# The causal mask of the forgetting attention moves from TensorE matmuls to VectorE additions in PSUM, and its scores run two units ahead

## The chip, the core and the metric

The kernel runs on one NeuronCore of a Trainium2 chip. The metric is the time of one execution on the device, in microseconds; less is better.

## The reference, cut to what matters

The program is a chain of three mixer blocks on 1024 tokens of 1024 features, and an MLP. The third block is a "forgetting" attention over 1040 positions (16 meta tokens and the 1024 tokens), 8 heads of 64, causal, with a decay that is added to the scores:

```
q, k, v, f_logit, b_gate, c_gate, u = split(xn @ w_in)
cum   = cumsum(log_sigmoid(f_logit + b_f))           # per head, over positions
s     = q @ k.T / sqrt(64) + cum[q] - cum[k]
s     = where(key position <= query position, s, -1e30)
y     = softmax(s) @ v
```

The output of the attention then goes through a norm per head, an output projection (with a convolution branch), an MLP of 4096 hidden features and a last norm. All inputs and the output are float32.

## The kernel before, in words

Everything is laid out with features on partitions and tokens in the free dimension. Every large matmul is split into three float32r products of high and low parts (L798), and GpSimd (POOL) makes the low parts of the weights. Each engine has its own instruction stream, written out by hand, and the streams meet at semaphores; there is no planner.

**The attention of the third block.** `unit2` cuts the work into 80 units, 10 for each of 8 heads. A unit is one or three tiles of 128 keys by up to 512 queries; keys are on partitions, so that a scores tile comes out already turned for the product with the values. Head by head, units s=0,1,2 serve the first 512 queries (widths 512, 400, and 272+144+16) and units 3 to 9 the second 512 (five of 512, one of 400, and one of 272+144+16). Below, a unit is called by its number n from 0 to 79, or by s = n mod 20 within a pair of heads (a "block" c of 20 units: c = 0 to 3). A mask is needed only where a tile crosses the diagonal: in s = 0, 1, 2, 7, 8, 9 of the first head and 10, 11, 12, 17, 18, 19 of the second; a unit with three tiles needs three of them (widths 128, 128, 16), the others one (112 or 128 wide). That is 80 masks in 48 units.

**TensorE's order** is `attention2` (L1235): in step n it runs the scores of unit n+1, then, where there is one, a tile of the search for row maxima (`max_tile`, called T below), in the last such step of a head a small transpose of the maxima (`max_turn`), and the values product of unit n (`values`, V below). `head_norm` follows two steps after each half of a head. The scores of unit n (`scores`, S below, L1182) go to PSUM bank 0, 1 or 5 by n mod 3, and wait until the exponential of unit n-3 has read that bank. Each tile is two accumulating matmuls (L1197 and L1198) and, on the diagonal, a third one in bfloat16 that adds -1e30 above it (L1202).

**ScalarE's order** (L1785 on): in step n the exponential of unit n (`weights_of`, L1756), and in given steps the squares of a finished half (L1763), the high parts of the next pair's keys and queries (s = 3, 4; L1737, L1742), the square roots of the last pair's norms (s = 5, L1767, which needs another activation table) and the high parts of the maxima (L1748).

**VectorE's order** (L2384 on): in step n `output2` and `norms` (copies out of PSUM, L2352 and L2360), the reciprocals of the last pair (`inverse`, s = 6 to 9, L2366), `scaled` (s = 10, L2371), `heads_lo` (s = 12, L2376), `conv_lo` (n = 6 to 9, L2380), the reduction of the maxima tile of that step (`max_part`, L2316), `max_lo` (L2326), and the low parts of the next keys and queries (s = 4, 5; L2302, L2306). The tiles of the row maxima have one place in PSUM (two in the first two heads), so `max_tile` waits for the `max_part` before it. They run in steps s = 8 to 15 for the first head of the next pair and 17 to 24 (that is, s = 0 to 4 of the next block) for its second head.

**SyncE's queue** (L612 on) brings the keys, queries and rows of a head: `slots`, `extended` (for the next pair) and `max_rows`, which writes the two rows of maxima (L579 to L583) that the scores of that head need. The first scores of a head (n mod 10 = 0) wait for both (L1190, L1191).

Of the kernel before, what the change touches and what calls it, by code (L numbers as in the profile page):

```python
# [28 lines left out]
P = 128  # L29
# [143 lines left out]
def build(nc, x, meta, weights, gains, taps, pool_w, pool_scale, conv_w, b_f, sinks, final_g, out):  # L173
    with ExitStack() as ctx:
# [26 lines left out]
        RBM = fixed("RBM", [P, L])  # L201
        RB = RBM[:, META:]
        IDENT = fixed("IDENT", [P, P])
        GROUPS = fixed("GROUPS", [P, P])
        IDENTB = fixed("IDENTB", [P, P], BF16)
        MASKB = fixed("MASKB", [P, P], BF16)
# [64 lines left out]
        VX = at("VX", [P, NB + 1, 4, 3 * HD], o_x)  # L271
        SQ2 = [at(f"SQ2_{n}", [P, HALF], o_xh + 43008 + 2048 * n) for n in range(2)]
        PT2 = [at(f"PT2_{n}", [P, HALF], o) for n, o in enumerate((o_xh + 47104, o_s[0] + 8704, o_s[0] + 10752))]
        HN = at("HN", [P, 2, HD], o_dist + 512)
        YH = at("YH", [P, 4, L], area + 16896, F32R)
        YL = at("YL", [P, 4, S], area + 33536, F32R)
# [126 lines left out]
        v2_taken = sem("v2_taken")  # L403
        s2_full = sem("s2_full")
        p2_ready = sem("p2_ready")
        pv_done = sem("pv_done")
        o2_sq = sem("o2_sq")
        o2_taken = sem("o2_taken")
# [27 lines left out]
        def unit2(n):  # L436

            h, r = divmod(n, PER_HEAD)
            half, i = (0, r) if r < len(UNITS2[0]) else (1, r - len(UNITS2[0]))
            at_col, tiles = 0, []  # L440
            for j in UNITS2[half][i]:
                q0 = max(half * HALF, P * j - META)
                w = (half + 1) * HALF - q0
                tiles.append((j, q0, at_col, w))
                at_col += w
            return h, half, tiles, at_col, i == 0, i == len(UNITS2[half]) - 1

        def half_end(m):

# [187 lines left out]
        def _(pool):  # L637
# [107 lines left out]
            for p in range(P_END):  # L745
                high(p)
                if p >= 1:
                    low(p - 1)
                for n, q in enumerate(ADDS):
                    if q == p:  # L750
                        add_tap(n)
                for b in BUILT.get(p, ()):
                    diagonals(b)
                if p == P_REST + 5:
                    pool.wait_ge(x_kept, 16 * KD)
                    g.memset(VX[:, :, :, HD:2 * HD], 1.0).then_inc(vx_init, 1)
                    pool.wait_ge(vx_init, 1)
                    for n in range(2):
                        own = slice(HD * n, HD * (n + 1))
                        other = slice(HD * (1 - n), HD * (2 - n))  # L760
                        init(g.memset(HN[own, n, :], 1.0 / HD))
                        init(g.memset(HN[other, n, :], EPS_B / HD))
                if p == P_REST + 9:
                    pool.wait_ge(cum_kept, 32)
                    init_extended(0)
                    init(ones_and_zeros(QM[0], 0))
                    initialized(1)
                if p == P_OUT2 + 1:
                    pool.wait_ge(psum_full, USE[C_OUT2])
                    init_slot(0)  # L770
                    initialized(2)
                    init_slot(1)
                    initialized(3)
                    init_extended(1)
                    initialized(4)
# [4 lines left out]
        def _(pe):  # L780
# [401 lines left out]
            def scores(n):  # L1182
# [11 lines left out]
                for j, q0, a, w in tiles:  # L1194
                    dst = bank((0, 1, 5)[n % 3])[:, a:a + w]
                    keys = slice(P * j, P * (j + 1))
                    nc.tensor.matmul(dst, KK[e][:, keys], QQ[e][:, q0:q0 + w], start=True, stop=False)  # L1197
                    m = nc.tensor.matmul(dst, KE[r][e][:, keys], QM[e][:, q0:q0 + w], start=False, stop=True)  # L1198
                    x = q0 - (P * j - META)
                    if x < P:  # L1200
                        y = min(P, x + w)
                        m = nc.tensor.matmul(dst[:, 0:y - x], MASKB[:], IDENTB[:, x:y], start=False, stop=True,  # L1202
                                             skip_group_check=True)
                m.then_inc(s2_full, 1)

            def values(n):
# [28 lines left out]
            def attention2():  # L1235

                scores(0)
                ended = {half_end(m_): m_ for m_ in range(2 * HEADS)}
                for n in range(NU):
                    if n + 1 < NU:  # L1240
                        scores(n + 1)
                    if n in MAXES:
                        max_tile(*MAXES[n])
                    if n in TURNS:
                        max_turn(TURNS[n])
                    values(n)
                    if n - 2 in ended:
                        head_norm(ended[n - 2])
# [137 lines left out]
        def _(act):  # L1386
# [363 lines left out]
            def weights_of(n):  # L1750

                h, half, tiles, width, first, last = unit2(n)
                act.wait_ge(s2_full, n + 1)
                if n >= 3:
                    act.wait_ge(pv_done, n - 2)
                nc.scalar.activation(PT2[n % 3][:, 0:width], bank((0, 1, 5)[n % 3])[:, 0:width], ACT.Exp,  # L1756
# [84 lines left out]
        def _(dve):  # L1841
# [536 lines left out]
            def conv_lo(c):  # L2378
                dve.wait_ge(cv_hi, c + 1)
                v.tensor_tensor(CVL[:, c, META:], CU[:, c, META:], CVH[:, c, :].bitcast(F32),  # L2380
                                ALU.subtract).then_inc(cv_split, 1)

            ended = {half_end(m) + 1: m for m in range(2 * HEADS)}
            for n in range(NU):  # L2384
                if n in ended:
                    output2(ended[n])
                if n - 2 in ended:
# [156 lines left out]
```

## Time and profile before

| | us |
|---|---|
| median of 3 runs | 2213.11 (2212.69 to 2214.77) |
| the profiled execution | 2215.7 |
| its span in the profile | 2213.9 |
| the attention stage in it (first scores to last values) | 1214.92 to about 1383.2 |
| TensorE busy over the span | 2138.0 (97%) |
| VectorE, ScalarE, GpSimd busy | 1112.1, 498.0, 761.2 |

Times in the rows below are microseconds from the start of the span, or nanoseconds where marked as the mean of one instruction. PE is TensorE's matmuls, PEld its weight loads, DVE is VectorE, ACT ScalarE, POOL GpSimd, SPq SyncE's queue. The ends of matmuls are modelled, so a matmul's record may overlap the next. The attention stage takes 8% of the span.

### The profile page before, as it was taken

To read this page: it belongs to the slowest core of one execution; us is meant where nothing else is said; L and a number is where in the kernel's file an instruction comes from. 1 tells how busy PE (TensorE), PEld (TensorE's weight loads), DVE (VectorE), ACT (ScalarE), POOL (GpSimd) and SP (SyncE) were. 2 spreads that over 40 slices of the span, in tenths; PEclk is the share of its full clock that TensorE was granted. 3 is DMA by queue.
4 is the path that set the end of the run, shared out by engine and by line. 5 is a ranking of instruction groups with operands and counts; after the bars stand their busy time and mean duration, and the time that the engine had idled before them with its cause. 6 is when DMAs were issued, how large, how long until landed. Compare 5 with 4: busy or idle time off the path is not lost.

```text
span 2213.9 us, 24021 instructions
## 1 busy us (share of the span) xinstructions
PE 2138.0 (97%) x9720; PEld 1669.2 (75%) x9720; DVE 1112.1 (50%) x1447; ACT 498.0 (22%) x816; POOL 761.2 (34%) x605
## 2 busy tenths in 40 slices
PE   7999999999998998989998999999999999999997
PEld 6887877776876767777886555777888888888886
DVE  6136563679998888250563575352322323313223
ACT  3003553321224413220211544211110100101102
POOL 3221115567765863444333000222222222222220
PEclk9999999999999999999999999999999999999999
DMA  4432016544444523437224441422222222222222
GB/s 177 139 116 69 33 57 243 174 146 152 171 162 134 170 89 130 152 135 245 95 78 131 96 96 25 152 96 76 95 95 95 95 95 95 95 95 95 95 95 105
DMA packets 71085, 259.85 MB, mean 117 GB/s; under 512 B 8960, under 2 KB 9216, under 8 KB 70208
## 3 DMA queue, kind: packets, MB, share of 16 engines
q1 hardware_dynamic: 40064, 148.69, 21.1%
q0 software_dynamic: 29808, 108.54, 13.8%
q8 instruction: 77, 1.26, 0.2%
q10 hardware_dynamic: 1104, 1.10, 0.2%
q14 instruction: 32, 0.26, 0.0%
HBM read 230.80 MB, written 12.65 MB: 110 GB/s over the span
## 4 chain that ended last, share of the span: by engine, by line
PE 61%; issue 25%; POOL 7%; DVE 4%; DMA 1%; ACT 1%; POOLq 0%; DVEq 0%; ACTq 0%
PE PS L798 57%; POOL WL L685 5%; DVE PS L2079 3%; PE PS L1052 2%; POOL WH L678 1%; DMA WH<-weights 1%; DVE OT L2475 0%; PE PS L907 0%; PE PS L1261 0%; PE PS L899 0%; ACT SQH L1522 0%; PE PS L1150 0%; DVE XLM L1849 0%; ACT VX L1706 0%; DVE PS L1864 0%
## 5 line engine op out<-in xcount | busy, mean ns | idle before, releaser
L798 PE MATMUL PS<-XHM,WH 128*128 128x512 f32 (+1 forms) x1976 | 691.4, 391 | 31.2 <-DVE XLM L1855 15.4
L798 PE MATMUL PS<-XLM,WH 128*128 128x512 f32 (+1 forms) x1976 | 673.8, 382 | 0.0
L798 PE MATMUL PS<-XHM,WL 128*128 128x512 f32 (+1 forms) x1976 | 671.0, 381 | 0.0
L678 POOL DMA_DIRECT2D WH<-weights x207 | 119.5, 578 | 1327.8 <-PE PS L798 1306.6
L685 POOL TENSOR_TENSOR WL<-WRAW,WH 128x1024 fp32r<-128x1024 f32 x207 | 502.5, 2428 | 27.4 <-DMA WH<-weights 23.2
L798 PEld LDWEIGHTS PS<-XHM,WH 128*128 128x128 f32 x1976 | 368.8, 190 | 125.7 <-issue 25.5
L798 PEld LDWEIGHTS PS<-XLM,WH 128*128 128x128 f32 x1976 | 376.3, 190 | 79.9 <-issue 3.3
L798 PEld LDWEIGHTS PS<-XHM,WL 128*128 128x128 f32 x1976 | 375.5, 190 | 75.5
L2079 DVE SCALAR_TENSOR_TENSOR PS<-G,TAPW,PS 128x512 f32<-128x512 f32 x348 | 262.7, 755 | 11.7
L2453 DVE TENSOR_TENSOR X<-X,PS 128x1024 f32<-128x1024 f32 x64 | 78.2, 1221 | 243.5 <-PE PS L798 243.5
L2443 DVE SCALAR_TENSOR_TENSOR TM<-PS,RBM 128x1024 f32<-128x1024 f32 x32 | 39.1, 1225 | 246.2 <-PE PS L798 246.2
L798 PE MATMUL PS<-AL,WH 128*128 128x512 f32 x512 | 159.5, 393 | 0.0
L798 PE MATMUL PS<-AH,WH 128*128 128x512 f32 x512 | 158.7, 391 | 0.0
L798 PE MATMUL PS<-AH,WL 128*128 128x512 f32 x512 | 158.2, 390 | 0.0
L1817 ACT ACTIVATE TM<-TM 128x1024 f32<-128x1024 f32 x32 | 33.9, 1060 | 550.2 <-DVE TM L2443 550.2
L798 PEld LDWEIGHTS PS<-AH,WL 128*128 128x128 f32 x512 | 96.1, 188 | 22.0
L798 PEld LDWEIGHTS PS<-AL,WH 128*128 128x128 f32 x512 | 96.2, 188 | 20.9
L798 PEld LDWEIGHTS PS<-AH,WH 128*128 128x128 f32 x512 | 96.2, 188 | 20.3
L1219 PE MATMUL PS<-PT,VX 128*128 128x512 f32 (+4 forms) x224 | 85.1, 481 | 2.9 <-ACT PT L1756 2.9
L740 POOL TENSOR_TENSOR RBM<-RBM,SQH 128x512 f32<-128x512 f32 x58 | 75.0, 1293 | 29.9 <-ACT SQH L1522 28.6
L2436 DVE TENSOR_TENSOR AL<-TM,AH 128x1024 fp32r<-128x1024 f32 x32 | 84.4, 2656 | 1.1 <-ACT AH L1819 1.1
L1864 DVE TENSOR_TENSOR PS<-PS,SQH 128x512 f32<-128x512 f32 x60 | 41.6, 695 | 64.8 <-ACT SQH L1409 63.9
(247 smaller groups left out, 2062.7 us busy)
## 6 DMA issues: line engine op xcount, KB each, us to landing
WRAW<-weights SPq DMA_DIRECT2D x207, 512.0 KB, 3.5
WH<-weights POOLq DMA_DIRECT2D x207, 512.0 KB, 4.5
XTOK<-x SPq DMA_DIRECT2D x8, 512.0 KB, 7.5
x_kept<-X SPq DMA_DIRECT2D x4, 1024.0 KB, 7.4
X<-x_kept SPq DMA_DIRECT2D x8, 512.0 KB, 5.6
x_kept<-X SPq DMA_DIRECT2D x8, 512.0 KB, 7.3
X<-x_kept SPq DMA_DIRECT2D x2, 2048.0 KB, 9.5
out<-OT SPq DMA_DIRECT2D x8, 512.0 KB, 2.6
```

Source lines behind the costliest of these rows:

```text
L678: g.dma_start(WH[:, u, :], weights[WORDER[p]]).then_inc(w_hi[u], 16)
L685: g.tensor_tensor(WL[:, u, :], WRAW[:, u, :], WH[:, u, :].bitcast(F32), ALU.subtract)\
L740: g.tensor_tensor(dst, SSUMH[1], SQH[:, 1, i % 2, :], ALU.add).then_inc(tap_added, 1)
L798: m = nc.tensor.matmul(dst[:, a:b], w, v[:, a:b], start=first and n == 0, stop=last and n == 2)
L1052: m = nc.tensor.matmul(bank(6), diagonal(b, i - TAP_BATCH[part]), G1[:, c, h * HALF + j:(h + 1) * HALF + j], start=i == 0, stop=i == TAPS - 1,
L1219: m = nc.tensor.matmul(o[:, q0 - half * HALF:q0 - half * HALF + w], VX[0:keys, j, c, HD * e:HD * e + P], PT2[n % 3][0:keys, a:a + w], star ...
L1817: nc.scalar.activation(TM[:, j % 2, :], TM[:, j % 2, :], ACT.Square).then_inc(a_sq, 1)
L1864: v.tensor_tensor(so_far if k < KD - 1 else SSUMH[h], so_far, SQH[:, h, k % 2, :], ALU.add).then_inc(h_added[h], 1)
L2079: then(v.scalar_tensor_tensor(out=acc, in0=src, scalar=tap, in1=acc, op0=ALU.mult, op1=ALU.add))
L2436: v.tensor_tensor(AL[:, g % 2, j, :], TM[:, j % 2, :], AH[:, g % 2, j, :].bitcast(F32), ALU.subtract).then_inc(a_split, 1)
L2443: v.scalar_tensor_tensor(out=TM[:, j % 2, :], in0=slot(use + j), scalar=0.0, in1=RB[:], op0=ALU.max, op1=ALU.mult).then_inc(evacuated, 1)
L2453: v.tensor_tensor(X[:, e, :], X[:, e, :], slot(use + e), ALU.add).then_inc(evacuated, 1)
```

## The change

The third matmul of a diagonal tile goes. In its place VectorE adds the mask in PSUM, with a float32 tile `MASKT` that lies where `GROUPS` was; GpSimd makes it in the step before it sets up the slots. The exponential of a masked unit waits for that addition. TensorE's scores now run two units ahead of the values instead of one. The additions stand at the head of each step on VectorE.

```diff
+        MASKT = at("MASKT", [P, P], o_groups)
...
+        def diagonal_columns(n):
+            h, half, tiles, width, first, last = unit2(n)
+            cols = []
+            for j, q0, a, w in tiles:
+                x = q0 - (P * j - META)
+                if x < P:
+                    cols.append((a, x, min(P, x + w)))
+            return cols
...
                 if p == P_OUT2 + 1:
+                    pool.wait_ge(yc_sum, 4)
+                    g.memset(MASKT[:], 0.0).then_inc(mask_init, 1)
+                    pool.wait_ge(mask_init, 1)
+                    g.affine_select(out=MASKT[:], in_=MASKT[:], compare_op=ALU.is_ge, fill=NEG, base=0,
+                                    pattern=[[1, P]], channel_multiplier=-1).then_inc(mask_init, 1)
                     pool.wait_ge(psum_full, USE[C_OUT2])
                     init_slot(0)
...
-                    x = q0 - (P * j - META)
-                    if x < P:
-                        y = min(P, x + w)
-                        m = nc.tensor.matmul(dst[:, 0:y - x], MASKB[:], IDENTB[:, x:y], start=False, stop=True,
-                                             skip_group_check=True)
...
                 scores(0)
+                scores(1)
                 for n in range(NU):
-                    if n + 1 < NU:
-                        scores(n + 1)
+                    if n + 2 < NU:
+                        scores(n + 2)
...
                 act.wait_ge(s2_full, n + 1)
+                if n in MASKED:
+                    act.wait_ge(s2_masked, MASKED[n])
...
+            def mask(n):
+                if n not in MASKED:
+                    return
+                dve.wait_ge(s2_full, n + 1)
+                for a, x, y in diagonal_columns(n):
+                    dst = bank((0, 1, 5)[n % 3])[:, a:a + y - x]
+                    ins = v.tensor_tensor(dst, dst, MASKT[:, x:y], ALU.add)
+                ins.then_inc(s2_masked, 1)
+
+            dve.wait_ge(mask_init, 2)
+            mask(0)
+            mask(1)
             for n in range(NU):
+                if n + 2 < NU:
+                    mask(n + 2)
                 if n in ended:
                     output2(ended[n])
```

## Rows read from the trace of the kernel before

**Rows 1.** The page, part 1: busy time, share and instructions of each engine.

```profile
PE 2138.0 (97%) x9720; PEld 1669.2 (75%) x9720; DVE 1112.1 (50%) x1447; ACT 498.0 (22%) x816; POOL 761.2 (34%) x605
```

**Rows 2.** Busy time by stretch: length, PE, PEld, DVE, ACT, POOL, clock, DMA share, GB/s.

```profile
1236.00:1257.00 21.00, 20.70 (x96) 11.86 (x95) 10.08 (x17) 6.97 (x13) 0.00 (x0) 1.00 0.25 52
...
1269.40:1282.50 13.10, 11.78 (x58) 7.29 (x57) 12.73 (x15) 6.98 (x12) 0.00 (x0) 1.00 0.74 154
...
1313.50:1326.60 13.10, 11.75 (x58) 7.30 (x57) 12.72 (x15) 6.98 (x12) 0.00 (x0) 1.00 0.74 154
```

**Rows 3.** The waits of the attention stage: who waited for whom, us, times, longest.

```profile
PE PS L1219 <- ACT PT L1756: 2.9, 4, 0.9
PE PS L1150 <- DVE SMALL L2316: 1.1, 4, 0.4
```

**Rows 4.** The timeline, values products of units 73, 74, 75, 76, 77 and 78.

```profile
1372.78 1.02 PE L1219 MATMUL PS<-PT,VX 128*128 128x512 f32 x2
...
1374.10 1.02 PE L1219 MATMUL PS<-PT,VX 128*128 128x512 f32 x2
...
1376.63 1.02 PE L1219 MATMUL PS<-PT,VX 128*128 128x512 f32 x2
...
1378.02 1.08 PE L1219 MATMUL PS<-PT,VX 128*128 128x512 f32 x2
...
1379.37 1.08 PE L1219 MATMUL PS<-PT,VX 128*128 128x512 f32 x2
...
1381.15 2.05 PE L1219 MATMUL PS<-PT,VX 128*128 128x400 f32 x8
```

**Rows 5.** VectorE's additions and subtractions with a PSUM operand, by shape: busy us, mean ns.

```profile
L1864 DVE TENSOR_TENSOR PS<-PS,SQH 128x512 f32<-128x512 f32 x60 | 41.6, 695 | 64.8 <-ACT SQH L1409 63.9
...
L1999 DVE TENSOR_TENSOR P<-PS,P 128x256 f32<-128x256 f32 x16 | 6.6, 413 | 0.0
...
L1971 DVE TENSOR_TENSOR SMALL<-SMALL,SINKS 128x4 f32<-128x4 f32 x16 | 2.6, 162 | 0.6
...
L2326 DVE TENSOR_TENSOR MXL<-PS,MXH 8x128 fp32r<-8x128 f32 x1 | 0.3, 269 | 0.0
```

**Rows 6.** The timeline of block 1, steps 26 to 31, VectorE, and TensorE's wait.

```profile
1272.52 4.96 DVE L2366 RECIPROCAL K<-K 128x256 f32<-128x256 f32 x3
...
1280.11 0.68 DVE L2352 COPY Q<-PS 64x512 f32<-64x512 f32 x1 [0.31 <-ACT SQ L1763]
...
1281.91 0.56 DVE L2316 TENSOR_REDUCE SMALL<-PS 128x1 f32<-128x400 f32 x1
...
1282.53 0.49 PE L1150 MATMUL PS<-KE,QE 128*128 128x512 f32 x1 [0.37 <-DVE SMALL L2316]
```

**Rows 7.** The timeline of block 1: squares, last exponentials after the tables, the values waiting.

```profile
1264.69 0.60 ACT L1763 ACTIVATE SQ<-PS 128x512 f32<-128x512 f32 x1 [0.72 <-PE PS L1219]
...
1272.17 1.08 ACT L1756 ACTIVATE PT<-PS 128x512 f32<-128x512 f32 x2
...
1272.82 1.13 PE L1219 MATMUL PS<-PT,VX 128*128 128x512 f32 x2 [0.88 <-ACT PT L1756]
```

**Rows 8.** The timeline before unit 40: the row of maxima leaves, values product 37.

```profile
1296.40 0.68 SPq L583 DMA_DIRECT2D QM<-MXL  x1
...
1296.75 1.10 PE L1219 MATMUL PS<-PT,VX 128*128 128x512 f32 x2
```

**Rows 9.** DMA traffic from 1295 to 1300, in 40 slices of 0.125 us.

```profile
GB/s 0 0 0 0 0 0 0 0 0 0 0 0 0 0 0 8 25 0 0 0 0 16 17 0 0 0 0 0 0 0 0 0 0 0 0 0 0 0 0 200
```

**Rows 10.** The timeline of block 0: convolution's low parts, a row of decays, the tile behind it.

```profile
1228.65 3.48 DVE L2380 TENSOR_TENSOR CVL<-G,CVH 128x1024 fp32r<-128x1024 f32 x3
...
1229.47 0.58 SPq L555 DMA_DIRECT2D KE<-cum_rows  x1
...
1232.87 0.33 PE L1150 MATMUL PS<-KE,QE 128*128 128x144 f32 x1 [0.84 <-DMA KE<-cum_rows]
```

**Rows 11.** The timeline of GpSimd ahead of the attention.

```profile
1204.84 0.20 POOL L709 MEMSET KK<- 128x112 f32 x1 [10.33 <-PE PS L798]
```

More of the change, by code:

```diff
@@ L203, in build @@
         IDENT = fixed("IDENT", [P, P])
+        o_groups = top[0]
         GROUPS = fixed("GROUPS", [P, P])
@@ L405, in build @@
         p2_ready = sem("p2_ready")
+        s2_masked = sem("s2_masked")
+        mask_init = sem("mask_init")
         pv_done = sem("pv_done")
@@ L446, in unit2 @@
             return h, half, tiles, at_col, i == 0, i == len(UNITS2[half]) - 1
+        def diagonal_columns(n):
[6 more added lines that the diff above has]
+            return cols
+        MASKED = {}
+        for n in range(NU):
+            if diagonal_columns(n):
+                MASKED[n] = len(MASKED) + 1
         def half_end(m):
```

## The prediction

> **What bounds the kernel now.** I read the page first: TensorE is busy for 97% of the span [rows 1], so the end is set by its stream nearly everywhere, and the change touches only the attention stage. Then the busy times by stretch, to see whether another engine bounds a part of the stage. In an ordinary stretch of 21 us VectorE is busy for 10.1 us. But in two stretches of 13.1 us, steps 25 to 31 of block 1 and the same steps of block 2, it is busy for 12.7, and TensorE for 11.8 [rows 2]. The timeline shows what is in them: reciprocals of 1.65 us each in steps 26 to 29, two copies, `scaled`, and the `max_part` of each step, and at their end TensorE stands 0.37 us at a T for the `max_part` before it [rows 6]. VectorE has one pause there, of 0.31 us. So: a TensorE-bound stage with two VectorE-bound islands. The list of waits says what else is to be won: TensorE's waits for exponentials are 2.9 us in all, for `max_part` 1.1 [rows 3].
>
> **TensorE's part of the change.** It loses 80 bfloat16 matmuls and their weight loads. Records overlap, so I price them by the distance from one values product to the next, late in block 3 where nothing else runs. V(73) with unmasked scores takes 1374.10 - 1372.78 = 1.32. V(75) with a 512-wide score and one mask takes 1.39: the mask costs 0.07. V(76) with 400-wide scores takes 1.35; 224 columns fewer at the full 2.4 GHz (clock 1.00 [rows 2]) would be 1.32 - 0.09 = 1.23: 0.12. V(77) with the three-tile unit takes 1.78 against 1.25 by columns, but its four narrow matmuls have weight loads that nothing hides, so its three masks cost between 3 x 0.07 = 0.21 and 0.53; I take 0.21, since the exposed loads stay [rows 4]. A group of three masked units is 0.40, there are 16: **6.4 us off TensorE's stream** (bounds 5.6 and 11.5).
>
> **VectorE's part.** Each mask is an addition on PSUM. Such operations take 695 ns at 512 columns and 413 at 256; the line through them gives 0.27 at 128, and the 8x128 subtraction, which reads PSUM, takes 0.269. 16 columns: 0.15, as a 4-column one in SBUF takes 0.162. Bounds for a wide one: 0.16 and 0.41 [rows 5]. I take 0.27, the row of the same width. The Trainium skill ("VectorE: DVE Perf Modes", the section on the trn2 errata) says that each small tile pays a fixed cost, and gives (N+151)/0.96 ns for a float32 addition, 0.29 us at 128 columns: by it the islands below would cost 0.2 us more each.
>
> **The islands.** A mask stands at the head of its step, ahead of the reciprocal and of the `max_part` that the next T waits for. Between step 25 and the T of step 31 fall the masks of units 27 to 32: eight wide ones and two of 16 columns, 8 x 0.27 + 2 x 0.15 = 2.46 us, on an engine that has 0.4 us free there. The pause of 0.31 stays in part, because the squares that it waits for come later too, and the mask of unit 32 must wait for scores that TensorE reaches late. So T(31) comes about 2.5 us later, in blocks 1 and 2 alike: **+5.0 us**, and TensorE's own savings in the islands buy nothing. Running the scores ahead does not cover this: what is late is not an exponential but the `max_part`, which has one place in PSUM.
>
> **Block 0.** There is no reciprocal there, but `conv_lo` in steps 6 to 9, three of them back to back, and T(8) waits 0.84 us for a row of decays [rows 10], which depends on the squares of unit 2, not on masks: what TensorE saves before it is lost. After it the 2.46 us of masks meet 1.1 us of free VectorE (from 1228.65 + 3.48 = 1232.1 to T(8)'s end at 1233.2), less 0.4 saved on TensorE after T(8): **+1.0 us**.
>
> **Block boundaries.** At each of three, two groups (0.8 us) come off TensorE. Against that, the scores of units 20, 40 and 60 are asked for one step earlier, and they need the row of maxima. For unit 40 it leaves at 1296.40, and TensorE would now want it when V(37) ends, at 1297.85 [rows 8]. Its packets pass from about 1297.6 to 1297.9 [rows 9]. When the semaphore comes no row shows; low end: with the last packet, no wait; high end: as for the row of decays, 3.4 us from issue to the matmul that waited [rows 10], 1299.8, a wait of 1.9. Its queue was full of large transfers, this one is empty, so I take 0.35. The Trainium skill ("DMA: Bandwidth & Descriptors", the anatomy of one DMA) has a fixed cost of about 2.0 us: 1298.4, a wait of 0.5; by it the sum is 0.5 us higher. In the first step of a block VectorE has to do three masks, a copy and a `max_part`; I give half a group, 0.2, for it. Left: 0.8 - 0.35 - 0.2 = 0.25, three times: **-0.75 us**. Units 30 and 50 start inside the islands, where such a wait is covered.
>
> **Block 3** has no T after step 64, so the masks between its reciprocals delay nothing that is due. It keeps 0.33 + 0.40 + 0.40 and 0.1 of the last wait: **-1.2 us**.
>
> **Two ahead.** TensorE waits 0.88 us at V(26), and likewise in blocks 2 and 3, for an exponential [rows 7]. It is late because ScalarE works without a pause from the squares (1264.69) over two table loads to 1272.17; the scores had long been there. The squares wait for V(22), which now also comes after one more S. So chain and TensorE's work shift alike: **0** (bounds 0 and -2.9). The bank of unit n+2 is free after the exponential of unit n-1, which V(n-1) has waited for anyway: no new wait. In the islands the exponentials wait behind VectorE's masks, with two steps of lead.
>
> **Edits at nothing.** GpSimd's two operations for `MASKT` wait for matmuls of the convolution's norm that are long done, and stand ahead of a wait of 10.33 us [rows 11], which hides them; without it they would put off the setting up of the slots by their own length, 0.2 us for the memset by the same row and a few tenths more for the select. SyncE issues the same DMAs in the same order; those that wait for a count of scores leave a step earlier, into queues that are idle then. Nothing after the stage changes but its start.
>
> **Sum.** 5.0 + 1.0 - 0.75 - 1.2 = +4.05 us. Against the profiled execution (2215.7, of which 1.8 lies outside the span) that is 2219.8; that execution was 2.6 above the median of 2213.11, so for the median I forecast **2217.2**. A measurement of this kernel can tell 0.2%, 4.4 us, from no change.
>
> **Rivals.**
> (B) *The islands are no bound.* If VectorE's additions overlap the tail of their neighbours or the T's have more slack than I read, the 6.4 us come off whole: 2206.7, and 2203.8 with the waits for exponentials. For it: VectorE is only half busy [rows 1]. Against it: 12.7 of 13.1 [rows 2] and a T that already waits. 17%.
> (C) *The row of maxima becomes the wait.* If it lands 3.4 us after issue, units 20, 40 and 60 stand 1.55 us longer each, and unit 10, whose rows leave behind the decays, as much again: 4 x 1.55 = 6.2, **2223.2**, slower. It decides from a landing about 1 us after the last packet. For it: rows 10. Against it: the packets pass 1.25 us after issue and the queue is empty. 15%.
> (D) *The look-ahead does not do what it says*, since the bank or the mask gates it, and the exponential waits behind a reciprocal in every step: the price is that of the islands, so it looks like the forecast, some 1 us worse. 5%.
>
> **How the numbers follow.** The forecast's case has 63%. Its own range comes from the mask's price: at 0.16 each, eight in each island and in block 0 cost 3 x 8 x 0.11 = 2.6 less, 2214.6; at 0.41, 3 x 8 x 0.14 = 3.4 more, 2220.6. A little over a third of this case (0.23) lies above +4.4, because 4.05 is close to it. Slower: 0.23 + 0.15 + 0.02 = 0.40. Faster: B without its weakest form, 0.15. Same: the rest, 0.45. For 8 in 10 the range takes in most of B and C: 2208.5 to 2222.
>
> **What would show it.** In the profile after: 80 additions of about 0.27 us; 16 groups gone from TensorE; VectorE without a pause over steps 25 to 31 and the T's of steps 29 to 31 waiting for `max_part` for 2 to 3 us in each of blocks 1 and 2; the wait for exponentials still at three times some 0.9; units 20, 40, 60 waiting a few tenths for a DMA. The distance from the first scores to the last values, now 168.3 us, becomes about 172. The forecast is wrong if TensorE's wait for `max_part` stays under 1.5 us in all (B), or if the first scores of a head wait over 1.5 us (C).

## The result, and the profile after

The changed kernel takes 2223.88 us (median of 5 runs, 2223.28 to 2226.28) against 2214.43 of the kernel before beside it: a ratio of 1.0044, 95% interval 1.0033 to 1.0055. It is slower by 9.5 us, which is above the forecast of 2217.2 and above the range. In the profiled executions the first scores start 2.0 us earlier than before (1212.91). I don't count that for the change: over the thirteen traces of this study that start lies between 1211.6 and 1214.9. What follows the last values takes the same time, 830.6 and 830.7 us. Between the two, from the first scores to the last values, stand 178.5 us instead of 168.3. All of the loss is in there, **10.26 us**.

The page of the changed kernel, part 1, answers to [rows 1]:

```profile
PE 2136.7 (96%) x9640; PEld 1666.7 (75%) x9640; DVE 1128.2 (51%) x1527; ACT 495.2 (22%) x816; POOL 760.2 (34%) x607
```

The 80 matmuls are gone and 80 VectorE instructions have come. The additions by shape, in the stretch of the attention (busy us, mean ns), beside [rows 5]:

```profile
L2412 DVE TENSOR_TENSOR PS<-PS,MASKT 128x128 f32<-128x128 f32 x48 | 12.6, 292 | 13.8 <-PE PS L1222 13.8
L2412 DVE TENSOR_TENSOR PS<-PS,MASKT 128x112 f32<-128x112 f32 x16 | 4.4, 277 | 22.2 <-PE PS L1222 22.2
L2412 DVE TENSOR_TENSOR PS<-PS,MASKT 128x16 f32<-128x16 f32 x16 | 2.7, 171 | 0.0
```

What TensorE waits for in the stage (1205 to 1400: who for whom, us, times, longest), beside [rows 3]; the 5.3 and one wait of 3.4 lie ahead of the first scores in both kernels:

```profile
PE PS L1189 <- DVE SMALL L2342: 6.2, 4, 3.4
PE PS L1174 <- DVE SMALL L2338: 5.8, 9, 1.6
PE PS L1238 <- ACT PT L1778: 5.8, 6, 1.7
PE PS L1221 <- DMA KK<-KL: 5.3, 1, 5.3
PE PS L1221 <- issue: 3.3, 4, 2.6
```

Four rows, four kinds of loss. The T's (L1174) wait 5.8 instead of 1.1, as forecast in kind. But the three transposes of the maxima (L1189) wait 0.95 each instead of 0.27, the values (L1238) wait twice in places that I had not looked at, and the scores of unit 10 (L1221) wait 2.6, which the profile puts down to no releaser ("issue"). By the code they wait for the head's keys and queries and for its row of maxima, which had left last, at 1231.39:

```profile
1234.09 0.47 PE L1221 MATMUL PS<-QQ,KK 128*128 128x512 f32 x1 [2.63 <-issue]
```

To see where the time goes, I took in each trace the start of the squares at the end of each half head, counted from the first scores, and summed the differences to the kernel before over five kinds of stretches. "Boundaries" are units 13 to 22, 33 to 42 and 53 to 62; "islands" are units 23 to 32 and 43 to 52, the two with reciprocals and maxima together.

| against before, us | start (to unit 2) | 3 to 12 | boundaries | islands | block 3, from 63 | stage |
|---|---|---|---|---|---|---|
| forecast | 0 | +1.0 | -0.75 | +5.0 | -1.2 | +4.05 |
| changed kernel | +2.30 | +1.94 | +2.00 | +3.97 | +0.05 | +10.26 |

The experiments below are read by the same table. There is one trace of each. From unit 13 on, stretches that an edit does not touch repeat within 0.03 us, unless the clock falls in one; the one exception is the boundary at unit 60 in the kernel with the mask last, 0.45 longer than its like. Ahead of that they do not: units 3 to 12 of two kernels that are alike there are +1.94 and +1.61, and the first column also holds a chance part, the time that TensorE takes to reach full clock.

### The profile page after: what moved, and what is told of

The parts are those of the page before. It is cut to its first block, busy times and chain, and to the rows that moved or that the text cites. A ratio compares the mean times of both kernels' runs of the same rounds, so it can differ in the third digit from the quotient of the medians.

```text
span 2222.1 us, 23948 instructions
## 1 busy us (share of the span) xinstructions
PE 2136.7 (96%) x9640; PEld 1666.7 (75%) x9640; DVE 1128.2 (51%) x1527; ACT 495.2 (22%) x816; POOL 760.2 (34%) x607
## 3 DMA queue, kind: packets, MB, share of 16 engines
q8 instruction: 76, 1.25, 0.2%
## 4 chain that ended last, share of the span: by engine, by line
PE 61%; issue 26%; POOL 7%; DVE 4%; ACT 1%; DMA 0%; POOLq 0%; DVEq 0%; ACTq 0%
PE PS L822 57%; POOL WL L704 5%; DVE PS L2101 3%; PE PS L1076 2%; POOL WH L697 1%; DVE OT L2512 0%; PE PS L931 0%; DMA WH<-weights 0%; PE PS L1281 0%; PE PS L923 0%; ACT SQH L1542 0%; PE PS L1174 0%; ACT VX L1726 0%; DVE PS L1886 0%; PE PS L1202 0%
## 5 line engine op out<-in xcount | busy, mean ns | idle before, releaser
L1238 PE MATMUL PS<-PT,VX 128*128 128x512 f32 (+4 forms) x224 | 86.7, 490 | 5.8 <-ACT PT L1778 5.8
```

The lines of the kernel that those rows point to most:

```text
L1238: m = nc.tensor.matmul(o[:, q0 - half * HALF:q0 - half * HALF + w], VX[0:keys, j, c, HD * e:HD * e + P], PT2[n % 3][0:keys, a:a + w], star ...
```

## The experiments

The theory after the result, P: the time is lost where VectorE's masks stand ahead of something due, and at the start. The rivals: L, that the look-ahead on TensorE costs it, and W, that VectorE's added work costs it wherever it stands. Eleven more kernels were run; each time below is the median of 5 or 11 executions, and the stage columns come from the one of them that was traced.

### Who masks, and how far ahead: a table of six

Masks on TensorE, on VectorE or nowhere; scores one or two units ahead. The kernel before and the changed one are two of the six.

**Only the look-ahead** (masks stay on TensorE):

```diff
                 scores(0)
+                scores(1)
...
-                    if n + 1 < NU:
-                        scores(n + 1)
+                    if n + 2 < NU:
+                        scores(n + 2)
```

> The kernel before with its masks on TensorE as they were; only the scores run two units ahead. Theory P (place): the change loses its time to VectorE, whose masks stand ahead of things that are due, and at the start; the look-ahead by itself costs only the wait of unit 10 for its row of maxima (2.6 us in the changed kernel, of which 0.8 stood at the T before). So 1 to 2 us above before, 2215.5 to 2216.5, the table of the exponential loaded early as before, T's in the islands waiting 0.4. Theory L (look-ahead): the order on TensorE is what costs, by rows of maxima and exponentials that come late against it: at least 5 us above before, 2219.5 or more.

**Only the masks** (the changed kernel, one unit ahead):

```diff
-                scores(1)
...
-                    if n + 2 < NU:
-                        scores(n + 2)
+                    if n + 1 < NU:
+                        scores(n + 1)
...
-            mask(1)
...
-                if n + 2 < NU:
-                    mask(n + 2)
+                if n + 1 < NU:
+                    mask(n + 1)
```

> The changed kernel with the scores one unit ahead again; VectorE masks unit n+1 at the head of step n. Theory P: the islands lose their 4 us as in the changed kernel, the first exponential's table is late too, and now exponentials wait for masks behind long VectorE operations; unit 10 gives its wait back. 2220 to 2226. Theory L: without the look-ahead the 6.4 us that TensorE saves come out: 2208 to 2212.

**No masks, one ahead:**

```diff
-                    x = q0 - (P * j - META)
-                    if x < P:
-                        y = min(P, x + w)
-                        m = nc.tensor.matmul(dst[:, 0:y - x], MASKB[:], IDENTB[:, x:y], start=False, stop=True,
-                                             skip_group_check=True)
...
-                                     scale=QK_SCALE).then_inc(p2_ready, 1)
+                                     scale=0.25 * QK_SCALE).then_inc(p2_ready, 1)
```

> The kernel before without any diagonal mask in the third block's scores (80 matmuls left out, nothing put in their place; the exponential's scale is a quarter, so that no value overflows). It prices what TensorE can save. Both theories: 16 groups of 0.40 us less what the islands, bound by VectorE, do not take (4 groups) and what block 0 loses at its row of decays (1 group): 11 x 0.4 = 4.4, so 2210.0. If the masks cost TensorE nothing beyond their overlap: within 1 us of before.

This kernel and the next leave the mask out, so what they compute is another thing; they only price it.

**No masks, two ahead** (both edits):

> No diagonal masks, as in the run without masks (same exponential scale), and the scores two units ahead. Its distance to the changed kernel is the price of VectorE's 80 additions. Theory P: 1 to 2 us above the run without masks, 2211 to 2212, so the additions cost 12 us. Theory L: 5 us or more above the run without masks, 2215 or more, with the changed kernel's waits for rows of maxima and its late start.

| against before, us | start | 3 to 12 | boundaries | islands | block 3 | stage | median | ratio, 95% |
|---|---|---|---|---|---|---|---|---|
| TensorE, two ahead | -0.52 | +0.80 | +0.97 | +0.01 | -0.56 | +0.69 | 2216.77 | 0.9998 to 1.0016 |
| VectorE, one ahead | +2.65 | +0.39 | -2.48 | +2.76 | +0.89 | +4.21 | 2218.15 | 1.0005 to 1.0023 |
| none, one ahead | +0.09 | -0.48 | -2.66 | +0.01 | -1.41 | -4.45 | 2211.09 | 0.9974 to 0.9992 |
| none, two ahead | +0.22 | +2.35 | -0.85 | 0.00 | -1.89 | -0.17 | 2213.95 | 0.9985 to 1.0003 |

The kernel before ran at 2214.86 beside these four. What follows:

- **TensorE's price was right.** Without masks, one ahead, -4.45 where 4.4 was worked out in advance, and the islands give back nothing (0.01): what TensorE saves there is waited away.
- **The look-ahead costs more than I had expected.** With masks on TensorE it costs 0.97 at the boundaries and 0.8 at unit 10 and gives 0.56 at the end; L wanted 5. But without masks it takes 4.3 us of the stage (-4.45 to -0.17; 2.9 by the medians) where 1 to 2 were expected: 1.8 at the boundaries and 2.8 in units 3 to 12, where the scores of unit 10 waited 2.48 and the clock was at half for 3.4 us behind them. So L is false as the whole cause, and true of a part that P had put too low.
- **The two together are worse than their sum.** By the medians, +1.9 and +3.3, but +9.5 together. At the boundaries masks on VectorE win 2.48 with the scores one ahead and lose 2.00 with them two ahead, where the look-ahead alone costs 0.97: 3.5 us appear only when both are there. My number for the masks alone, 2220 to 2226, was too high: the boundaries gained nearly as much as with no masks at all. (Of the two medians alone the first, +1.9, is not clear of no change.)

### The place of the mask in VectorE's step

The changed kernel, with the mask moved behind all else in the step:

```diff
             for n in range(NU):
-                if n + 2 < NU:
-                    mask(n + 2)
...
                 if s == 5 and c + 1 < PAIRS:
                     queries_lo(c + 1)
+                if n + 2 < NU:
+                    mask(n + 2)
```

> The changed kernel with the mask of unit n+2 moved from the head of VectorE's step n to its end, behind the copy, the reciprocal and max_part. Theory P (what stands behind the mask is what is late): the T's and the turn of the maxima get their max_part earlier by one unit's mask and by the wait for scores(n+2). Turn waits 0.95 back to about 0.4 (3 x 0.55), T(29) 1.5 to about 1.0 and no dip of the clock behind it (0.5 and 0.4), the last exponentials of block 3 not behind the late scaling (1.5): some 4 us below the changed kernel, 2219 to 2220.5. Rival W (it is VectorE's work that is too much, wherever it stands): within 1 us of the changed kernel, 2223 to 2225.

2217.22 us, ratio 1.0006 to 1.0024 to before, and a stage of +2.33 instead of +10.26 (start +2.52, then +0.31, boundaries -0.46, islands +1.85, block 3 -1.89, some 0.4 of which give back the unit of scores by which TensorE leads). The place of the same 80 additions is worth 7.9 us of the stage (6.3 by the medians, each against the kernel before beside it), where some 4 was expected. W is false as the cause, but a part of it stands: against the kernel with no masks and two ahead, the additions at the end of the step still cost 2.3 at the start, where the table is late, 1.85 in the islands and 0.4 at the boundaries. The reason why the place counts can be read at s = 15, VectorE's timeline of the changed kernel:

```profile
1250.98 0.28 DVE L2412 TENSOR_TENSOR PS<-PS,MASKT 128x112 f32<-128x112 f32 x1 [1.47 <-PE PS L1222]
1251.29 0.69 DVE L2382 COPY K<-PS 64x512 f32<-64x512 f32 x1
1252.01 1.23 DVE L2338 TENSOR_REDUCE SMALL<-PS 128x1 f32<-128x1024 f32 x1
```

TensorE's transpose behind it:

```profile
1253.69 0.27 PE L1189 MATMUL PS<-IDENT,SMALL 128*8 128x128 f32 x1 [0.95 <-DVE SMALL L2342]
```

and of the kernel with the mask last:

```profile
1250.20 0.69 DVE L2382 COPY K<-PS 64x512 f32<-64x512 f32 x1 [0.81 <-PE PS L1251]
1251.41 1.23 DVE L2338 TENSOR_REDUCE SMALL<-PS 128x1 f32<-128x1024 f32 x1 [0.51 <-PE PS L1177]
...
1252.94 0.28 DVE L2412 TENSOR_TENSOR PS<-PS,MASKT 128x112 f32<-128x112 f32 x1
```

```profile
1253.09 0.27 PE L1189 MATMUL PS<-IDENT,SMALL 128*8 128x128 f32 x1 [0.44 <-DVE SMALL L2342]
```

In the first, VectorE stands 1.47 us for the scores of unit 17, which TensorE issues two steps ahead of their use, while what the copy behind the mask needs was ready (the records of the head norm's matmuls end at 1250.28). The copy then pushes the last `max_part` of the head, and the transpose waits 0.95. In the second it waits nearly as long in sum, 1.32, but for the things that are due, and the transpose waits 0.44. The mask's cost is not its 0.28 us: it is the wait of the mask, handed on to all that stands behind it. One unit further ahead makes that wait longer, which fits that the two edits together cost more than their sum.

Block 3 shows it once more. In the changed kernel mask(69) stands 0.81 us among the reciprocals, `scaled` comes late, and ScalarE's next instruction in order is the copy that needs it, with the exponential of unit 72 behind. ScalarE's timeline, and TensorE's values 72:

```profile
1379.10 1.06 ACT L1793 ACTIVATE YH<-Q 128x1024 fp32r<-128x1024 f32 x1 [3.33 <-DVE Q L2393]
1380.06 1.00 ACT L1778 ACTIVATE PT<-PS 128x432 f32<-128x432 f32 x2
```

```profile
1380.62 0.73 PE L1238 MATMUL PS<-PT,VX 128*128 128x272 f32 x2 [1.68 <-ACT PT L1778]
```

With the mask last this wait is gone; the stretch of units 70 to 72 goes from +1.68 to -0.27.

### The islands by themselves

The changed kernel, with the masks of units 27 to 32 and 47 to 52 left on TensorE:

```diff
-            if diagonal_columns(n):
+            if diagonal_columns(n) and not (27 <= n <= 32 or 47 <= n <= 52):
...
+                    x = q0 - (P * j - META)
+                    if x < P and n not in MASKED:
+                        y = min(P, x + w)
+                        m = nc.tensor.matmul(dst[:, 0:y - x], MASKB[:], IDENTB[:, x:y], start=False, stop=True,
+                                             skip_group_check=True)
```

> The changed kernel, but the masks of units 27 to 32 and 47 to 52, which fall among the reciprocals of blocks 1 and 2, stay on TensorE; the other 36 masked units on VectorE, scores two ahead. Theory P: the two stretches come back to their length before (1.16 and 1.02 us, 1.16 and 0.63 us shorter than in the changed kernel): 4 us below it, 2219.9, T(29) waiting 0.3 or less, and no dip of the clock at 1284. Theory L: they stay long, since the order of the scores is the same: less than 1 us below.

The islands are back to 0.00 and the rest is as in the changed kernel (+2.12, +1.61, +2.03, 0.00, +0.07; stage +5.83). So 3.97 us belong to those twelve units, as the forecast had it; the median, 2221.59 (ratio 1.0022 to 1.0049), is only 2.3 below the changed kernel's, where 4 was expected; in the traced execution the first scores came 1.8 us later than in the changed kernel's, and the medians may carry such shifts too. What one mask costs there is read in block 2 of the changed kernel, VectorE's timeline:

```profile
1322.53 0.28 DVE L2412 TENSOR_TENSOR PS<-PS,MASKT 128x128 f32<-128x128 f32 x1
1322.73 1.73 DVE L2388 RECIPROCAL K<-K 128x256 f32<-128x256 f32 x1
1324.42 0.58 DVE L2412 TENSOR_TENSOR PS<-PS,MASKT 128x128 f32<-128x128 f32 x3
1324.90 1.74 DVE L2388 RECIPROCAL K<-K 128x256 f32<-128x256 f32 x1
1326.56 0.26 DVE L2412 TENSOR_TENSOR PS<-PS,MASKT 128x112 f32<-128x112 f32 x1
1326.73 1.74 DVE L2388 RECIPROCAL K<-K 128x256 f32<-128x256 f32 x1
```

From start to start a mask takes 1322.73 - 1322.53 = 0.20, 0.17 at 112 columns, and a unit's three 0.48, though their records last 0.28, 0.26 and 0.58: the next instruction begins before a record ends. The ten of an island come to 1.72 (0.18 + 0.20 + 0.48 + 0.17 + 0.20 + 0.49), not 2.46, and block 2 is 1.79 us longer. The rest, 0.39, is in block 1 only, where the clock fell; in the run with one wait below it did not fall there, and that block is 1.80 longer. In the kernel with the mask last the islands cost only 0.94 and 0.91: the stretch up to the values of unit 29 still loses 0.92, the one up to unit 32 nothing instead of 0.63. So in the islands too half of the price hangs on the place.

TensorE's T(29) and T(49) in the changed kernel:

```profile
1281.98 0.39 PE L1174 MATMUL PS<-KE,QE 128*128 128x272 f32 x1 [1.53 <-DVE SMALL L2338]
...
1328.89 0.40 PE L1174 MATMUL PS<-KE,QE 128*128 128x272 f32 x1 [1.61 <-DVE SMALL L2338]
```

The stretches behind them (length, PE, PEld, DVE, ACT, POOL, clock, DMA share, GB/s):

```profile
1283.90:1287.40 3.50, 3.50 (x11) 2.12 (x10) 2.85 (x7) 0.94 (x3) 0.00 (x0) 0.53 0.37 73
...
1330.80:1334.30 3.50, 2.30 (x12) 1.29 (x10) 3.02 (x7) 1.31 (x3) 0.00 (x0) 1.00 0.37 75
```

After the first wait TensorE went down to half clock for 3.4 us; after the second, which was longer, it did not.

### The start

ScalarE waits for a masked unit's mask alone:

```diff
-                act.wait_ge(s2_full, n + 1)
                 if n in MASKED:
                     act.wait_ge(s2_masked, MASKED[n])
+                else:
+                    act.wait_ge(s2_full, n + 1)
```

> The changed kernel, but ScalarE waits for masked units for the mask's semaphore alone, not first for the scores' and then for the mask's. Theory P: the load of the exponential's table (1.28 us) then starts early again, right behind the copy of the maxima, and not behind the first mask; exponential 0 starts 1.3 us earlier, values 0 do not wait 0.73, and the distance from the first scores to the squares of unit 2 falls from 10.0 to 8.7 to 9.0 (7.7 before). About 1.2 us below the changed kernel, 2222.7. Rival: the table waits for whatever the exponential waits for; nothing changes, 10.0.

ScalarE's timeline, the changed kernel:

```profile
1214.57 1.28 ACT L1778 ACT_TABLE_LOAD   x1 [6.57 <-DVE PS L2412]
1215.86 1.42 ACT L1778 ACTIVATE PT<-PS 128x512 f32<-128x512 f32 x3
```

and with one wait:

```profile
1209.30 1.28 ACT L1779 ACT_TABLE_LOAD   x1
1215.69 1.12 ACT L1779 ACTIVATE PT<-PS 128x512 f32<-128x512 f32 x2 [5.11 <-DVE PS L2413]
```

With two waits ahead of the exponential, the load of its table waits too, here for the first mask; with one it goes ahead of the wait, as before (1209.88). In the trace the start falls from +2.30 to +0.49, so this part of P holds in the stage, and a bit better than expected. But the whole did not become faster: 2223.85 us (ratio 1.0033 to 1.0061), against 2222.7 expected. In the traced execution the stage is +10.60: the clock fell in two other places, in units 3 to 12 (+2.67 instead of +1.94), for 3.4 us behind a wait of 2.53 at unit 10, and in block 2:

```profile
1329.90:1336.30 6.40, 6.40 (x19) 4.22 (x20) 4.17 (x9) 2.96 (x5) 0.00 (x0) 0.50 0.31 63
```

At least 6.4 us at half clock, behind a T(49) that waited 1.68: that island is +3.54, the undisturbed one beside it +1.80. But these two falls are not what keeps the median up. The traced execution is one of the two long ones of five (2225.50 and 2225.53, at a mean granted clock of 0.981 and 0.980); the other three, at 0.983 to 0.985, took 2223.25 to 2223.85, and the changed kernel at 0.983 and 0.984 took 2223.28 to 2223.88. The 1.8 us that the start gives back in the trace are in no total, and where they go stays open.

Over the thirteen traces the start falls in two groups: where the table is loaded early, TensorE runs 3.4 to 6.5 us of the first twelve at half clock (eight traces, before 5.3); where it is loaded behind the first mask, 9.1 to 9.8 (five traces). In these five values 0 wait, 0.73 us in four (1216.60 in the changed kernel) and 1.84 in the one with the scores one ahead, and before the first scores TensorE had stood for some 5 us.

### The row of maxima

The kernel with the mask last, but the first unit of each head only one ahead:

```diff
-                    if n + 2 < NU:
+                    if (n + 1) % PER_HEAD == 0 and n + 1 < NU:
+                        scores(n + 1)
+                    if n + 2 < NU and (n + 2) % PER_HEAD:
                         scores(n + 2)
```

> The run with the mask last, but the scores of the first unit of each head, which need the head's row of maxima, are issued one step later, so only one unit ahead. Theory P: the waits for the row go, 0.24 three times and most of the 2.0 before unit 10: 2215 (1.5 to 2.3 us below the run with the mask last). Rival: at unit 10 the tile T(8) then waits for the row of decays, issued only 2 us earlier, as in the kernel before (0.84): then 1 to 1.5 us, 2216.

2214.73 us, ratio 0.9991 to 1.0009: level with before. The boundaries go from -0.46 to -2.28, which is what no masks at all would give there with the scores one ahead (-2.66) but for 0.4. I had counted the waits of 0.24 only; the boundaries gave 0.47, 0.44 and 0.91. The trace of the mask-last kernel had a wait of 0.67 at unit 60, which I had not put into the expectation. The others show that the printed wait is not the price: it counts from the modelled end of the values product. From the start of V(17) to what follows it, the kernel before:

```profile
1252.69 1.10 PE L1219 MATMUL PS<-PT,VX 128*128 128x512 f32 x2
1253.23 0.69 PE L1197 MATMUL PS<-QQ,KK 128*128 128x272 f32 x1
```

and the changed one:

```profile
1255.63 1.10 PE L1238 MATMUL PS<-PT,VX 128*128 128x512 f32 x2
1256.97 0.47 PE L1221 MATMUL PS<-QQ,KK 128*128 128x512 f32 x1 [0.24 <-issue]
```

That is 1.34 instead of 0.54, and 1.33 and 1.32 at the other two boundaries: the row holds TensorE's stream up by 0.8 us each time. The kernel with masks on TensorE, two ahead, has no printed wait there and still 1.10, 1.07 and 1.09. At unit 10 the rival is what happened: the 2.0 us of the scores are gone, and T(8) waits for the row of decays instead:

```profile
1233.49 0.33 PE L1174 MATMUL PS<-KE,QE 128*128 128x144 f32 x1 [1.72 <-DMA KE<-cum_rows]
```

So units 3 to 12 went from +0.31 to -0.02 only. This trace also has the islands at +5.01 instead of +1.85, with half clock for 3.4 and 6.8 us behind T's that waited 1.47 and 1.45.

### Repairs that add, and a version that beats both

Three repairs at once (mask last, one wait, island masks on TensorE):

> Three repairs of the changed kernel at once: the mask at the end of VectorE's step, ScalarE waiting for the mask's semaphore alone, and the masks of units 27 to 32 and 47 to 52 on TensorE. Theory P: the parts add up. From the run with the mask last (2.3 us longer than before from the first scores to the last values) come off 1.5 to 2.0 at the start and 0.93 twice in the islands: -1.3 against before, 2213. What could spoil it is a fall of the clock behind the wait of unit 10, 0.7 to 1.5 us. If the parts do not add (a repair only uncovers the next wait), above 2215.5.

Stage -0.72 (start +0.11, then +2.01, boundaries -0.96, islands 0.01, block 3 -1.89), 2215.65 us, ratio 0.9994 to 1.0012. In the stage the parts add roughly: -1.3 was the sum, the named spoiler came (half clock for 3.4 us behind a wait of 2.14 at unit 10; units 3 to 12 are 1.7 longer than with the mask last), and start and boundaries gave 1.1 more than counted. The median is as before, and by 0.15 on the side that was to speak against adding. Its executions stand in two groups: five at 2212.91 to 2214.00, about the 2213 expected, with a mean clock of 0.982 to 0.985, and six at 2215.65 to 2216.12, at 0.981 or 0.982.

The other way, leave the look-ahead out and mask on VectorE only where it has nothing due:

```diff
-            if diagonal_columns(n):
+            if diagonal_columns(n) and (17 <= n % 20 or n % 20 <= 2) and 17 <= n <= 62:
```

on top of the one-ahead kernel with the masks on VectorE, the others on TensorE as in the diff of the islands.

> Scores one unit ahead; VectorE masks only units 17 to 22, 37 to 42 and 57 to 62, around the block boundaries, where neither reciprocals nor the first exponential are; TensorE masks the others. Theory P: these are the places where the run with all masks on VectorE, one ahead, gained on before (0.52 + 0.30, 0.52 + 0.34, 0.51 + 0.29): 2.5 us below before, 2212.3, and the rest as before. Rival: the gain there was only a loss of the stretches ahead given back; then before's time, 2214.8 or above.

2212.10 us, ratio 0.9982 to 1.0000; the boundaries are -2.43 (0.50 + 0.30, 0.50 + 0.34, 0.50 + 0.29), as expected to the tenth, all else within 0.1 but the start (+0.48). And with block 3 two ahead, the masks of units 67 to 79 on VectorE, last in the step:

```diff
-            if diagonal_columns(n) and (17 <= n % 20 or n % 20 <= 2) and 17 <= n <= 62:
+            if diagonal_columns(n) and ((17 <= n % 20 or n % 20 <= 2) and 17 <= n <= 62 or n >= 67):
...
-                    if n + 1 < NU:
-                        scores(n + 1)
+                    if n <= 64:
+                        scores(n + 1)
+                    if 64 <= n < NU - 2:
+                        scores(n + 2)
...
-                if n + 1 < NU:
+                if n < 64:
                     mask(n + 1)
...
+                if 64 <= n < NU - 2:
+                    mask(n + 2)
```

> The run with VectorE's masks around the block boundaries (scores one ahead, mask at the head of the step), and from step 64 on, where no maxima are left, the scores run two ahead and VectorE also masks units 67 to 79, each at the end of its step. Theory P: to the 2.4 us of the boundaries come those of block 3, where the run with the mask last shows steps of -0.53, -0.27 and -1.09, of which 0.4 only gives back the unit of scores that it runs ahead: 1.5. So 3.9 below before, 2210.3. Theory W (VectorE's masks cost as much as TensorE's wherever other work is dense): block 3 gives nothing, 2212.

**2210.96 us, ratio 0.9974 to 0.9992: faster than before by 0.17%, 3.8 us by that ratio** (3.0 by the medians), and than the changed kernel by some 13 us. All eleven executions lie below the lowest of the 27 of the kernel before beside them. What TensorE waits for in the stage:

```profile
PE PS L1221 <- DMA KK<-KL: 5.0, 1, 5.0
PE PS L1189 <- DVE SMALL L2348: 4.4, 4, 3.4
PE PS L1243 <- ACT PT L1784: 3.0, 4, 1.0
PE PS L1174 <- DVE SMALL L2344: 1.1, 4, 0.4
PE PS L1174 <- DMA KE<-cum_rows: 1.0, 1, 1.0
```

It is the list of the kernel before [rows 3], with 45 matmuls fewer. The stage is -4.97, of which -1.00 is the start, where nothing was changed: this trace has 3.4 us at half clock there instead of 5.3. Without that, -4.0, the 3.9 expected. The trace is of the shortest of the eleven executions (2207.11). Of block 3's -1.66, 0.56 is what the look-ahead alone gave in the first table.

## Why the prediction was wrong, step by step

**The bound: right.** TensorE's stream with two islands of VectorE. Removing all masks left the islands where they were, to 0.01 us.

**TensorE's 6.4 us: right as a price per group.** A group of masks measured 0.5 and 0.3 at each boundary (0.40 in the mean, as priced), and leaving all of them out gave 4.45, where eleven groups were counted. The whole 6.4 came off in no run.

**The islands: the mechanism right, the size too large.** +5.0 forecast, +3.97 measured, of which 1.79 and 1.79 are masks and 0.39 the clock. The term that was off is the mask, 0.27 by its record's duration, 0.18 by the distance to the next start. Rows of the kernel before show that distance too: three reciprocals in a row take 4.96, 1.65 each [rows 6]. The Trainium skill ("VectorE: DVE Perf Modes", the section on the trn2 errata) gives (N+151)/0.96 ns, 0.29 us at 128 columns and 0.174 at 16; the records' means, 292 and 171 ns, agree. It is the duration of one, and no price in a dense stretch: by it the islands were to cost more still, and they cost less. The prediction also takes the place in the step for granted; with the masks last the islands cost 1.85 in sum.

**Block 0: failed.** "What TensorE saves before it is lost", +1.0, against +4.24 with the start. Two mechanisms were not seen. The activation table: I had looked for waits of instructions and not at where the table load stood, in the open, with 5 us of room; the change moved it behind the first mask (+1.8 to 2.3, with the longer time at half clock). And unit 10: the row of maxima there leaves behind six DMAs of the next pair's rows, and the scores that need it now come a step earlier (2.63 instead of the T's 0.84). Rival C named this one, at 1.55; for units 20 to 60 it did not happen, the row came 1.9 us after issue and not 3.4. (C's own sum is 0.2 too low: 2217.2 and 6.2 are 2223.4.)

**Boundaries: failed, in sign, on both prices.** -0.75 forecast, +2.00 measured. The larger step that failed is "half a group, 0.2, for it": the mask's work of 0.28 was counted, and not that it must itself wait for scores two units away, 1.47 us with the last `max_part` behind it. Moving the masks to the end gave back 2.46 at the three boundaries (0.97, 0.99 and 0.50). The other is the row of maxima, 0.35 each: its landing was right, 1.89 and 1.88 from issue to the waiting matmul, but the prediction let TensorE want it only "when V(37) ends", at 1297.85, the end of a modelled record. The scores behind V(37) had started 0.54 after its start, at 1297.29, so the wait was counted some 0.56 too short. The printed waits, 0.24, 0.23 and 0.22, have the same fault; the stream is held up by 0.8, and the first units issued late gave back 1.82 in sum, some 0.45 of it the long wait at unit 60. The Trainium skill ("DMA: Bandwidth & Descriptors", the anatomy of one DMA) has about 2.0 us of fixed cost for a DMA that GpSimd issues; this one is SyncE's, and in a queue that is empty the trace is close to that figure. The prediction says of the islands that the mask "must wait for scores that TensorE reaches late", and did not carry that to where VectorE has time to stand.

**Block 3: failed.** "The masks between its reciprocals delay nothing that is due": they delay `scaled`, by which ScalarE's order holds an exponential. -1.2 forecast, +0.05 measured; with the mask last -1.89, so the gain was there.

**Two ahead at 0: half right.** The wait for exponentials behind the square roots stays, 1.04 three times instead of 0.88. The look-ahead costs nothing in the islands (+0.01), but 0.97 at the boundaries with masks on TensorE and 1.81 without masks. **Edits at nothing: right.** GpSimd's two operations took 206 and 293 ns at 1192.6 and 1193.0, far ahead of any need.

Of the signs, the one that was to prove the forecast wrong upward was a first unit of a head that waits over 1.5 us; unit 10 did. The whole miss in the stage is 6.2 us: 3.2 up to unit 12, 2.75 at the boundaries and 1.25 in block 3, less 1.0 in the islands. All that was too low lay in places that I had priced at little or nothing; the place I had worked out was too high.

## What to carry to other kernels

An instruction added to an in-order engine costs its own time plus its wait, and the wait is paid by what stands behind it: put it after all that is due in that step, the more so the further ahead it works. With the same 80 additions the stage grew by 10.3 us when they stood at the head of the step and by 2.3 at its end. Price a wait by the distance between starts where the profile models ends: a printed wait of 0.24 us was 0.8 of the stream. When a change adds a wait before an activation, look at where the table load of that activation stands in the trace. Move work to the idle engine only in those stretches where it has idle time; here 45 of the 80 masks gain 3 to 4 us, and all 80 cost up to 9.5.

## What the runs showed of the hardware that was not expected

- **VectorE's instructions overlap by about 0.1 us.** Additions of 128 columns on PSUM have records of 0.28 to 0.29 us and stand 0.18 to 0.20 apart in a dense stretch.
- **Where a table load stands depends on the number of waits ahead of its activation.** With one wait it ran 5 us before that wait was over (1209.30); with two it ran only when the mask was there that the second one waits for (1214.57). It was so in all five kernels with two waits on exponential 0, and in all eight with one.
- **The clock can fall behind a stall of about 1.5 us, and does so irregularly.** In five kernels (the changed one, masks one ahead, mask last, one wait, first units late) the T of unit 29 or 49 waited 1.2 to 1.7 us, ten times in all. TensorE went down to half clock (0.50, 1.2 GHz) behind five of the ten, whose waits were 1.45 to 1.68, for three times 3.4 us and twice 6.8; it did not behind the other five, 1.21 to 1.61. Each such fall cost 0.4 to 2.4 us. At unit 10 three waits of 2.14, 2.48 and 2.53 had 3.4 us at half clock behind them, and three of 2.04, 2.30 and 2.63 had none. What decides it stays open. In the two runs with the island masks on TensorE the stalls in the islands were gone, and no fall stood there.
